# Level products of a gated recurrence on column tiles of 32 keys, with only the queries that meet them

### What does this kernel compute?

```python
bc = jnp.cumsum(to_chunks(logf, HG_DK), axis=3)
causal = jnp.tril(jnp.ones((HG_CHUNK, HG_CHUNK), dtype=bool))[:, :, None]
...
diff = bt[:, :, :, None, :] - bt[:, :, None, :, :]
decay = jnp.exp(jnp.where(causal, diff, -jnp.inf))
scores = jnp.einsum('bhtc,bhsc,bhtsc->bhts', qt, kt, decay)
intra = jnp.einsum('bhts,bhsv->bhtv', scores, vt)
```

### What does the change do?

The products of a level no longer run over 128 keys at a time. The weights are now 32 keys (hK columns), written to the 32 PSUM partitions that belong to them, with the 32 queries of the same tokens, of which the level's 16 are taken in levels 1 to 5 and all 32 in the diagonal. In level 0, only the first 32 keys of each chunk are taken, with the 32 queries of the second half. That makes 8 matmuls per head in level 0 and 16 in each other level, instead of 4: 416 in all instead of 224. The masked copies still read the same parts of the bank, and everything else is as it was.

```diff
                     q_, k_ = (hQ, hK) if lev < 6 else (hq, hk)
+
+                    tiles = [(at, at + 32) for at in range(0, S, 64)] if lev == 0 else [(at, at) for at in range(0, S, 32)]
                     for h in range(HH):
                         bank = bank_wait(e, ("lev", lev, h))
-                        for pr in range(TB):
-                            c = slice(pr * P, (pr + 1) * P)
-                            mm = e.matmul(of_level(lev, bank[:, c]), k_[:, h, c], of_level(lev, q_[:, h, c]), start=True, stop=True)
+                        for k0, q0 in tiles:
+                            r, c = k0 % P, slice(q0, q0 + 32)
+                            o, q = (t if lev == 0 else of_level(lev, t) for t in (bank[r:r + 32, c], q_[:, h, c]))
+                            mm = e.matmul(o, k_[:, h, k0:k0 + 32], q, start=True, stop=True, skip_group_check=True)
                         mm.then_inc(hgs["lev_done"], 1)
```

### What does the profiler show before the change?

How to read it: one execution, slowest core, us unless ns; L and a number is a source line. 1 busy time by engine, 2 the same in 40 slices (tenths; PEclk the granted TensorE clock), 3 DMA queues, 4 the chain that set the end, 5 groups by cost and what they waited for, 6 DMA issues and landing times.

```text
span 1594.4 us, 22178 instructions
## 1 busy us (share of the span) xinstructions
PE 1580.6 (99%) x7398; PEld 1273.2 (80%) x7398; DVE 637.4 (40%) x1072; ACT 694.0 (44%) x1196; POOL 752.0 (47%) x585
## 2 busy tenths in 40 slices
PE   8999999999999999999999999999999999999998
PEld 7877777788888888888878887777888888888887
DVE  5344356444345554122476444443452222210234
ACT  5555454434444444233442545654353333322342
POOL 5633266544544445443676334333544444444441
PEclk9999999999999999999999999999999999999999
DMA  6432222222433333332322224222333333333331
GB/s 185 144 80 55 72 73 60 80 80 80 119 94 88 95 105 106 96 97 73 102 77 67 73 67 132 67 68 72 106 95 97 99 94 97 107 100 98 94 98 60
DMA packets 103203, 145.52 MB, mean 91 GB/s; under 512 B 11093, under 2 KB 56894, under 8 KB 102990
## 3 DMA queue, kind: packets, MB, share of 16 engines
q1 hardware_dynamic: 102958, 142.30, 31.2%
q10 hardware_dynamic: 160, 2.11, 0.3%
HBM read 142.24 MB, written 2.13 MB: 91 GB/s over the span
## 4 chain that ended last, share of the span: by engine, by line
PE 98%; ACT 0%; DMA 0%; issue 0%; DVE 0%; SPq 0%; POOL 0%; DVEq 0%; ACTq 0%
PE bank L1627 88%; PE bank L1548 2%; PE bank L1575 2%; PE bank L1563 2%; PE bank L1755 2%; DMA xtok<-in_x 0%; PE bank L1743 0%; PE bank L1778 0%; PE bank L1795 0%; PE bank L1734 0%; PE bank L1735 0%; PE bank L1789 0%; PE bank L1816 0%; PE bank L1688 0%; PE bank L1803 0%
## 5 line engine op out<-in xcount | busy, mean ns | idle before, releaser
L653 POOL TENSOR_TENSOR w_lo<-w_raw,w_hi 128x512 fp32r<-128x512 f32 x516 | 687.0, 1340 | 774.9 <-ACT w_hi L853 773.8
L853 ACT ACTIVATE w_hi<-w_raw 128x512 fp32r<-128x512 f32 x516 | 318.6, 627 | 650.1 <-PE bank L1627 578.0
L1627 PE MATMUL bank<-h_hi,w_lo 128*128 128x512 f32 x1248 | 492.4, 395 | 6.2 <-DVE h_lo L1393 2.3
L1627 PE MATMUL bank<-h_hi,w_hi 128*128 128x512 f32 x1248 | 487.1, 390 | 0.0
L1627 PE MATMUL bank<-h_lo,w_hi 128*128 128x512 f32 x1248 | 486.4, 390 | 0.0
L1627 PEld LDWEIGHTS bank<-h_hi,w_lo 128*128 128x128 f32 x1248 | 234.8, 188 | 56.7 <-issue 8.4
L1627 PEld LDWEIGHTS bank<-h_hi,w_hi 128*128 128x128 f32 x1248 | 234.6, 188 | 50.0
L1627 PEld LDWEIGHTS bank<-h_lo,w_hi 128*128 128x128 f32 x1248 | 235.0, 188 | 47.0
L1232 DVE TENSOR_TENSOR bank<-bank,rstd 128x512 f32<-128x512 f32 x88 | 60.1, 699 | 260.7 <-PE bank L1627 260.7
L1627 PE MATMUL bank<-g_hi,w_lo 128*128 128x512 f32 x352 | 137.1, 389 | 0.0
L1627 PE MATMUL bank<-g_hi,w_hi 128*128 128x512 f32 x352 | 137.0, 389 | 0.0
(11 more groups left out here) (283 smaller groups left out, 1788.9 us busy)
## 6 DMA issues: line engine op xcount, KB each, us to landing
w_raw<-in_w_in SPq DMA_DIRECT2D x168, 256.0 KB
w_raw<-in_w_ffn_up SPq DMA_DIRECT2D x88, 256.0 KB
w_raw<-in_w_ffn_down SPq DMA_DIRECT2D x88, 256.0 KB
w_raw<-in_w_ffn_gate SPq DMA_DIRECT2D x88, 128.0 KB
w_raw<-in_w_ffn_up SPq DMA_DIRECT2D x88, 128.0 KB
w_raw<-in_w_out SPq DMA_DIRECT2D x32, 256.0 KB
w_raw<-in_w_branch_a SPq DMA_DIRECT2D x16, 256.0 KB
w_raw<-in_w_branch_b SPq DMA_DIRECT2D x16, 256.0 KB
```

Source lines behind the costliest of these rows:

```text
L653: e.tensor_tensor(w_lo[:, pos % SPLIT_SLOTS, :], w_raw[:, pos % RAW_SLOTS, :], w_hi[:, pos % SPLIT_SLOTS, :].bitcast(F32), ALU.subtract).t ...
L853: e.activation(w_hi[:, pos % SPLIT_SLOTS, :], w_raw[:, r, :], ACT.Copy).then_inc(hi_full, 1)
L1627: mm = e.matmul(ps[banks + n][:, :], l, r, start=k == 0 and i == 0, stop=k == p.kc - 1 and i == 2)
```

### What were the times without the change?

| what | value |
|---|---|
| time, median of 3 (lowest to highest) | 1596.26 us (1595.64 to 1597.36) |
| profiled execution, its own time | 1596.08 us |
| its span | 1594.4 us |
| TensorE (PE) busy | 1580.6 us, 99% of the span |
| weight loads (PEld) busy | 1273.2 us, 80% |
| VectorE, ScalarE, GpSimd busy | 637.4, 694.0, 752.0 us |
| chain that ended last | PE 98% of the span |
| of it, L1755 (level products) | 2% |

### What did the forecast say?

It took TensorE to bound the kernel, though not throughout the changed stretch. Gains of 2.8 us at the hgate wait and 2.4 in levels 5 and 6, less 1 for the clock, made 4 us; it predicted 1593.0 us, between 1589.5 and 1597.0.

### Did it help?

Change in run time: -0.31%.

The changed kernel takes 1591.65 us (median of six, 1589.59 to 1592.44) against 1596.33 us for the kernel before beside it: ratio 0.9969, 95% interval 0.9958 to 0.9979, so 4.7 us or 0.3% faster. The profiled execution has a span of 1589.8 us; before it was 1594.4 us.

What follows compares the result with a forecast made beforehand.

Steps and rivals of the forecast that it cites:

- The path: Levels 0 to 6: early savings become waits for hK and hgate; levels 5 and 6 count fully.
- the 4 us of the sum: Whole kernel: 2.8 + 2.4 - 1 = 4 us gained, at 35 ns a matmul.
- what a narrow matmul costs: Level products: 30 to 40 ns with 32 weight columns and 16 queries, 64 a level, 1.9 to 2.6 us.
- what set the old pace: Level products before: 128 weight columns, not the stream, set 110 ns a matmul, 3.52 us a level.
- much of the saving is off the path: Levels 0 to 4: factors come every 10.0 us up to level 3, so a shorter level 0 becomes a wait.
- the gain at the hgate wait: Before level 5: TensorE arrives 6 us earlier but gains only 2.5 to 3 us, as VectorE is nearly full.
- the clock: The 24 matmuls after the hgate wait: a slower clock costs up to 1 us more.
- levels 5 and 6: The two levels after the hgate wait: 1 to 1.5 us gained each, counting fully.
- 8 to 12 us: All seven levels: what they would give back if every saving counted.
- the case of nearly no gain: Level products: if a pair costs about 50 ns, nearly nothing is gained; weighed almost as heavily as the sum.
- The way to the other side: Small float32 matmuls: a floor of 62 ns or more, seven levels add about 3 us, 1599 us; slower given 0.13.

### Why was the prediction right, and where it was not?

The measured outcome is 1591.65 us against 1596.33 us, 4.7 us faster. The main cause: TensorE does each of the two last levels of the recurrent branch in 1.25 to 1.28 us instead of 3.52 to 3.57, and only these two lie where TensorE itself sets the pace. With the column tiles in these two alone (levels 5 and 6) the kernel took 1592.15 us against 1595.95 us; with them in levels 0 to 4 alone 1595.66 us, no measurable difference. The 11.3 us that TensorE saves in those five levels became waits, nearly all of it: for hK and hQ, the factors of the next level, which VectorE, ScalarE and GpSimd still finish about every 10 us; and for VectorE to empty the banks of one projection (hgate), the last wait before level 5. With the length of those factors halved in levels 1 to 5, which leaves out the scaling for two of the four heads, the same change was worth 14.2 us (1592.95 to 1578.79 us).

The path was foreseen rightly, and the 4 us of the sum came close, but its largest term rests on two errors that cancel:

- **Wrong, and saved by luck: what a narrow matmul costs.** The prediction read a level before as 32 matmuls of 110 ns. The program has 16, each with two records in the trace, so they took 220 ns each. In the same way its 64 ns for weights of 64 columns on two tiles is the time of a record. Its estimate of 30 to 40 ns, scaled down from there, is for a record too; but it was multiplied by 64 matmuls, to 1.9 to 2.6 us a level. With the 128 records that a level has, the same estimate gives 3.8 to 5.1 us, longer than the 3.52 us before. Measured were 10 ns a record, 20 ns a matmul and 1.25 to 1.28 us a level. The step that failed is this pace, three to four times too slow for what it counted; the halved count hid most of it.
- **What it left out: tiles in turn overlap more than the columns say.** Put in sequence, one tile after the other, the same matmuls took 41 ns each and 2.65 us a level; on four tiles in turn 20 ns. The kernel before shows it for weights of 64 columns as well: 4 state products on one tile took 1.02 us, and 8 on two tiles in turn also 1.02. The Trainium skill, "TensorEngine Tiling (Array Packing)", section on tiling modes, says that different tiles can load weights and multiply in parallel; by 2.65 and 1.28 us the trace agrees, by a factor of 2.07.
- **Right, as far as shown: what set the old pace.** The prediction held that 128 weight columns set it and not the queries streamed, since 64 and 128 moving columns took the same. With 32 weight columns and the same 64 moving, on four tiles in turn, a matmul took 32 ns instead of 220. No run changed the width of the weights alone on one tile: the 41 ns in sequence go with 16 or 32 moving columns. The Trainium skill, "TensorE: Matmul & The Clock Gate", section on LDWEIGHTS, says that the load's time goes by the number of columns; in the trace it grows with them, but less than in proportion, with loads of 192, 137 and 109 ns for 128, 64 and 32 columns.
- **Right: much of the saving is off the path.** It said that level 0 would become a wait, that the factors would come every 10.0 us, and that the hgate wait would still end the stretch. Level 1 started at 823.71 us, at the end of its hK (820.26 plus 3.35), after a wait of 2.44 us that was not there before. The period was 9.8 to 10.4 us; the prediction's own rows have one of 10.0 and one of 10.3.
- **Wrong in size: the gain at the hgate wait.** It was put at 2.5 to 3 us, from 3.5 us that VectorE waited for TensorE while it copied levels 3 and 4 out. Its waits there did shrink, to 0.4 us, but the hgate wait ended only 2.05 us sooner from the start of level 0. VectorE's own work did not stay the same. It made the exponents of level 5 from 854.28 to 858.79 us, 4.5 us, instead of 3.3 us (854.74 to 858.01): counted from level 0 they began 0.95 us sooner and ended 0.29 us later. Before they could begin, VectorE waited 2.75 us for GpSimd's hK, which took 3.84 us instead of 2.85; its own hQ beside it took 1.23 us instead of 3.73, so that these two changes nearly cancel.
- **Nearly right: the clock.** Up to 1 us of loss was expected from the longer wait; the 24 projection matmuls behind it took 8.55 us instead of 7.34 in the profiled execution, 1.2 us more. The granted clock was 0.50 from 866 to 870 us, 1.2 of 2.4 GHz, after waits of 2.03 and 3.15 us.
- **Wrong in size: levels 5 and 6.** They were to give 1 to 1.5 us each and gave 2.27 and 2.29 us. That follows from the cost of a matmul.
- **The sum.** It had 2.8 us at the hgate wait, less 1 for the clock, plus 2.4 us in levels 5 and 6: 4.2 us, and so 1592.1 us. The 1593.0 us given lies between that and the case of nearly no gain. Its "8 to 12 us" for all seven levels is 7 to 11 by its own terms. Measured in that stretch were 2.05, less 1.2, plus 4.6, less 0.1 for the projection between, from a level 0 that began 0.5 us later. The errors have opposite signs, and the larger one, in the cost of a matmul, left the kernel 1.35 us faster than the forecast.
- **The way to the other side fell.** A floor of 62 ns for a small float32 matmul is refuted by 20 ns in turn and 41 ns in sequence.

### What carries over to other kernels?

Before costing a faster step, find from the trace the latest of its inputs at each repetition. If the chain that makes the inputs has a period of 10 us and TensorE needs 8.3 us plus the step, a step under 1.7 us is worth no more than one of 1.7 us. The part behind the last such wait is the part that counts in full: here two of seven levels.

Before scaling a cost by instruction, divide the records of the trace by the matmuls that the program's loops issue: here two to one. A pace read per record and a count read from the source don't go together.

When TensorE multiplies small float32 blocks, narrow weights with few queries and an order that goes through the four column tiles in turn both help: 220 ns a matmul with 128 weight columns, and 41 and 20 ns for four times as many here, 3.52, 2.65 and 1.28 us a level. And a saving that turns into idle time of TensorE can cost again by its clock, so a cheaper version whose waits stay short may end nearly as early: the kernel with 2.65 us a level took 1592.40 us, where the one with 1.28 us took 1591.65, and their intervals overlap.

### What did the runs show of the hardware that was not expected?

- Float32 matmuls with 32 weight columns and 16 or 32 moving columns start every 20 ns on four column tiles in turn, 36 ns on two (level 0, 32 of them in 1.14 us), and 41 ns on one. With 128 weight columns they start every 220 ns.
- The trace has two records for each of these float32 matmuls, with 128, 64 and 32 weight columns alike (112, 28 and 416 matmuls, with 224, 56 and 832 records), and one for each transpose (16 and 16).
- Streams on the four tiles overlap: 64 matmuls with 16 or 32 moving columns took 1.25 to 1.28 us, with 64 columns 2.05 us, with 128 columns 3.63 us. The last is 227 ns for a set of four, where one of 128 weight columns took 223 ns.
- After each run of column-tiled matmuls the following 36 projection matmuls took 8.38 us instead of 8.26. The 0.12 us may be the price of changing the tiling; no run tested it.
- VectorE's and GpSimd's times went by which of the two had started first. When VectorE began hQ 0.10 us before GpSimd's hK of the same level, they took 1.23 and 3.84 us; when it began 0.20 us behind, 3.73 and 2.85 us. No run set this apart, so its cause is not shown.
- Waits of nearly the same length went with different clocks. After 1.91 us the granted clock stayed at 1.00 (24 projection records in 5.72 us); after 2.04 us in the kernel before it was 0.79 on average over 865 to 873 us (7.34 us). Before level 1 it stayed at 1.00 from 824 to 826 us after 2.37 us with levels 0 to 4 changed, and was 0.50 there after 2.44 us with all of them changed. Which waits cost the clock can't be told from their length alone in these runs.
